# Rotary by a VectorE shuffle, reordered query heads, and value products moved, in a two-stack fp32 transformer kernel

**Profile.** One profiled execution on the slowest core, in us unless ns is written; L12 is line 12 of the kernel. 1 busy time (PEld: TensorE's weight loads), 2 busy tenths in 40 slices (PEclk: granted clock), 3 DMA queues, 4 the chain that ended last, 5 costly groups with the idle time before them and its releaser, 6 DMA issues.

```text
span 3439.4 us, 49065 instructions
## 1 busy us (share of the span) xinstructions
PE 3328.3 (97%) x17528; PEld 2846.8 (83%) x17528; DVE 1981.0 (58%) x2194; ACT 1640.6 (48%) x2243; POOL 502.1 (15%) x426
## 2 busy tenths in 40 slices
PE   6999999999999989999999999999969999999998
PEld 5888888888888778888888888888769889898897
DVE  4667654545444456667544444444556775667765
ACT  4444455555444444454455554443434464544643
POOL 4444500000000015445300000000001000020000
PEclk9999999999999999999999999999989999999998
DMA  5455554455555445555545545555533334343342
GB/s 195 170 172 185 172 177 168 165 177 169 193 194 192 169 162 177 177 177 175 179 161 175 171 171 184 192 193 183 179 135 130 123 126 151 138 158 123 120 145 98
DMA packets 155021, 567.22 MB, mean 165 GB/s; under 512 B 17296, under 2 KB 17344, under 8 KB 154368
## 3 DMA queue, kind: packets, MB, share of 16 engines
q1 hardware_dynamic: 153216, 555.81, 47.3%
q0 software_dynamic: 1680, 9.67, 0.8%
HBM read 563.32 MB, written 2.10 MB: 164 GB/s over the span
## 4 chain that ended last, share of the span: by engine, by line
PE 94%; DVE 3%; ACT 1%; issue 1%; DMA 1%; POOL 0%; DVEq 0%; ACTq 0%; POOLq 0%
PE acc L1431 22%; PE acc L1433 22%; PE acc L1432 22%; PE acc L1642 6%; PE acc L1644 6%; PE acc L1643 6%; PE work L1468 1%; DVE w_lo L913 1%; PE work L1494 1%; PE work L1720 1%; PE work L1721 1%; PE work L1691 1%; PE work L1621 1%; PE work L1622 1%; PE work L1623 0%
## 5 line engine op out<-in xcount | busy, mean ns | idle before, releaser
L913 DVE TENSOR_TENSOR w_lo<-raw,w_hi 128x1024 fp32r<-128x1024 f32 x1056 | 1407.9, 1343 | 1200.1 <-ACT w_hi L551 929.5
L551 ACT ACTIVATE w_hi<-raw 128x1024 fp32r<-128x1024 f32 x832 | 876.5, 1059 | 980.4 <-PE acc L1433 977.0
L1431 PE MATMUL acc<-w_hi,hT_hi 128*128 128x512 f32 x2816 | 1115.4, 396 | 0.0
L1433 PE MATMUL acc<-w_hi,hT_lo 128*128 128x512 f32 x2816 | 1099.2, 390 | 0.0
L1432 PE MATMUL acc<-w_lo,hT_hi 128*128 128x512 f32 x2816 | 1097.2, 390 | 0.0
L1433 PEld LDWEIGHTS acc<-w_hi,hT_lo 128*128 128x128 f32 x2816 | 529.2, 188 | 113.0
L1432 PEld LDWEIGHTS acc<-w_lo,hT_hi 128*128 128x128 f32 x2816 | 530.3, 188 | 106.4
L1431 PEld LDWEIGHTS acc<-w_hi,hT_hi 128*128 128x128 f32 x2816 | 529.9, 188 | 105.1
L565 ACT ACTIVATE w_hi<-raw 128x1024 fp32r<-128x1024 f32 x224 | 236.1, 1056 | 396.0 <-PE acc L1644 382.8
L1642 PE MATMUL acc<-h_hi,w_hi 128*128 128x272 f32 x1152 | 344.7, 299 | 0.0
L1644 PE MATMUL acc<-h_hi,w_lo 128*128 128x272 f32 x1152 | 333.2, 289 | 0.0
(11 more groups left out here) (314 smaller groups left out, 3598.9 us busy)
## 6 DMA issues: line engine op xcount, KB each, us to landing
raw<-weights SPq DMA_DIRECT2D x1056, 512.0 KB, 3.3
mat<-mats POOLq DMA_DIRECT2D x2, 1536.0 KB, 7.7
X<-x_in POOLq DMA_DIRECT2D x1, 2048.0 KB, 12.8
out<-out_rows SPq DMA_DIRECT2D x8, 256.0 KB, 2.3
par<-params POOLq DMA_DIRECT2D x2, 640.0 KB, 8.8
cst<-consts POOLq DMA_DIRECT2D x1, 872.0 KB, 5.8
cst<-consts POOLq DMA_DIRECT2D x1, 768.0 KB, 13.7
ropeC<-rope POOLq DMA_DIRECT2D x2, 256.0 KB, 8.8
```

What stands on the lines that cost most here:

```text
L551: act.activation(w_hi[:, slot, :], raw[:, slot, :], ACT.Copy).then_inc(hi_ready, 1)
L913: dve.tensor_tensor(w_lo[:, s % RING, :], raw[:, s % RING, :], w_hi[:, s % RING, :], ALU.subtract)\
L1431: pe.matmul(o, stat[0][:, kc, token], hi, start=(kc == 0), stop=False)
L1433: ins = pe.matmul(o, stat[1][:, kc, token], hi, start=False, stop=(kc == KC - 1))
```

**Starting point.**

- median of 3: 3442.09 us (3440.69 to 3442.84)
- profiled execution: 3441.07 us, span 3439.4 us
- TensorE (PE) busy: 3328.3 us, 97%
- VectorE (DVE) busy: 1981.0 us, 58%
- ScalarE (ACT) busy: 1640.6 us, 48%
- GpSimd (POOL) busy: 502.1 us, 15%
- chain that ended last: PE 94%, DVE 3%, ACT 1%
- mean granted TensorE clock: 0.987

**Reference program.**

```python
def _hybrid_layer(h, pos, w_in, ..., w_out, ln_post_g, ln_post_b):
    proj = h @ w_in
    (c_val, c_glu, c_gate, q, k, v, a_gate, r_x, r_gate) = jnp.split(proj, split_pts, axis=-1)
    ...                                     # convolution branch
    q = _partial_rotary(q.reshape(B, L, 16, 64), pos)      # 16 query heads
    k = _partial_rotary(k.reshape(B, L, 4, 64), pos)       # 4 key heads, 4 query heads on each
    v = v.reshape(B, L, 4, 64)
    att = _sliding_window_sink_attention(q, k, v, attn_sinks).reshape(B, L, 1024)
    y_attn = att * jax.nn.silu(a_gate)
    ...                                     # gated linear recurrence
    mixed = jnp.concatenate([y_conv, y_attn, y_lru], axis=-1) @ w_out
    return _layer_norm(DEEPNORM_ALPHA * h + mixed, ln_post_g, ln_post_b)

def _partial_rotary(x, pos):                # the first 16 of 64 features: 8 pairs (i, i + 8)
    ...
    rot = jnp.concatenate([x1 * cos - x2 * sin, x2 * cos + x1 * sin], axis=-1)
    return jnp.concatenate([rot, x[..., ROT_DIM:]], axis=-1)
```

**Patch.** The two partners of a rotary pair are 8 partitions apart, so VectorE swaps them by a shuffle within groups of 32 partitions; the sign moves into the table of sines. Query heads are reordered on the host so that a query tile holds one head of each of two neighbouring key heads: a key tile then serves as projected, and both its halves are used. Gates, sinks and output rows follow the same order. `keys` handles both key tiles at once after half 14. The value products of a query tile move from `at == 6` into the next tile's slot for scores, one half later, before the scores. ScalarE's copy of their result moves from `at == 4` to `at == 5`.

```diff
+PAIR = [i + 8 if i < 8 else i - 8 if i < 16 else i for i in range(32)]
...
-            def keys(l, g):
-
-                b = 2 * (g % 2)
-                dve.wait_ge(kv2_turned, 5 * l + g + 1)
-                dve.tensor_tensor(K2[:, g, :], work[:, b, 0:TOK], cst2[:, E_COS:E_COS + TOK], ALU.mult).then_inc(k2_ready, 1)
-                dve.tensor_tensor(rs2[:, :], work[:, b + 1, 0:TOK], cst2[:, E_SIN:E_SIN + TOK], ALU.mult).then_inc(k2_ready, 1)
-                dve.wait_ge(k2_ready, 12 * l + 3 * g + 2)
-                dve.tensor_tensor(K2[:, g, :], K2[:, g, :], rs2[:, :], ALU.add).then_inc(k2_ready, 1)
-                dve.wait_ge(k2_ready, 12 * l + 3 * g + 3)
+            def keys(l):
+
+                dve.wait_ge(tile_copied, 40 * l + MADE[KEY + 1])
+                x = PJ[:, KEY:KEY + 2, :]
+                cos, sin = (cst2[:, e:e + TOK].unsqueeze(1).to_broadcast([P, 2, TOK]) for e in (E_COS, E_SIN))
+                dve.stream_shuffle(K2[:, :, :], x, PAIR).then_inc(k2_ready, 1)
+                dve.tensor_tensor(Kc[:, :, :], x, cos, ALU.mult).then_inc(k2_ready, 1)
+                dve.wait_ge(k2_ready, 4 * l + 1)
+                dve.tensor_tensor(K2[:, :, :], K2[:, :, :], sin, ALU.mult).then_inc(k2_ready, 1)
+                dve.wait_ge(k2_ready, 4 * l + 3)
+                dve.tensor_tensor(K2[:, :, :], K2[:, :, :], Kc[:, :, :], ALU.add).then_inc(k2_ready, 1)
 
             def query(l, c):
                 n = 8 * l + c + 1
-                dve.wait_ge(q_rotated, n)
+                dve.wait_ge(tile_copied, 40 * l + MADE[QUERY + c])
 
                 if c:
                     dve.wait_ge(scored2, n - 1)
-                dve.tensor_tensor(Qr[:, :], work[:, 3, 0:TOK], cst2[:, E_SIN:E_SIN + TOK], ALU.mult).then_inc(q_ready, 1)
-                dve.wait_ge(q_ready, 2 * n - 1)
+                dve.stream_shuffle(Qr[:, :], PJ[:, QUERY + c, :], PAIR).then_inc(q_ready, 1)
+                dve.wait_ge(q_ready, 3 * n - 2)
+                dve.tensor_tensor(Qr[:, :], Qr[:, :], cst2[:, E_SIN:E_SIN + TOK], ALU.mult).then_inc(q_ready, 1)
+                dve.wait_ge(q_ready, 3 * n - 1)
                 dve.wait_ge(q_cos, n)
                 dve.tensor_tensor(Qr[:, :], Qr[:, :], Qc[:, :], ALU.add).then_inc(q_ready, 1)
...
-                if 13 <= g <= 16:
-                    keys(l, g - 13)
+                if g == 14:
+                    keys(l)
...
-                pe.matmul(work[:, b, 0:TOK], cst2[:, E_SEL + P * e:E_SEL + P * e + P], PJ[:, ch, :], start=True, stop=True)
-                pe.matmul(work[:, b + 1, 0:TOK], cst2[:, E_SELROT + P * e:E_SELROT + P * e + P], PJ[:, ch, :],
-                          start=True, stop=True).then_inc(kv2_turned, 1)
...
-                pe.matmul(work[:, 3, 0:TOK], cst2[:, E_ROT:E_ROT + P], PJ[:, QUERY + c, :], start=True, stop=True).then_inc(q_rotated, 1)
...
             def values(l, c):
...
-                v = slice(HD * (c // 2), HD * (c // 2) + HD)
                 for a in range(2):
+                    v = slice(HD * (2 * (c // 4) + a), HD * (2 * (c // 4) + a) + HD)
...
             def after(l, g):
-                if g == 9:
+                if g == 13:
 
                     pe.wait_ge(tile_copied, 40 * l + 4)
-                    turn_keys(l, 0)
-                    turn_keys(l, 1)
-                if g == 11:
-                    turn_keys(l, 2)
-                    turn_keys(l, 3)
-                if g == 13:
                     turn_values(l)
-                    rotate(l, 0)
                 c, at = divmod(g - ATT_START, ATT_STEP)
-                if 0 <= c < 8:
-                    if at == 0:
-                        scores(l, c)
-                    if at == 1 and c < 7:
-                        rotate(l, c + 1)
-                    if at == 5:
-                        turn_p(l, c)
-                    if at == 6:
-                        values(l, c)
+                if at == 0 and 1 <= c < 9:
+                    values(l, c - 1)
+                if at == 0 and 0 <= c < 8:
+                    scores(l, c)
+                if at == 5 and 0 <= c < 8:
+                    turn_p(l, c)
```

More of the change, by code:

```diff
@@ L81 @@
 ATT_START, ATT_STEP = 16, 7
-E_ID, E_ROT, E_SEL, E_SELROT = 0, P, 2 * P, 4 * P
-E_COS = 6 * P
+PAIR = [i + 8 if i < 8 else i - 8 if i < 16 else i for i in range(32)]
+E_ID = 0
+E_COS = P
 E_SIN = E_COS + TOK
@@ L260, in build_program @@
         mem.at = stack_base
-        K2 = mem.place("K2", [P, 4, TOK])
+        K2 = mem.place("K2", [P, 2, TOK])
+        Kc = mem.place("Kc", [P, 2, TOK])
         TT = mem.place("TT", [P, 4, TOK])
@@ L292, in build_program @@
         set2, prep, prep_exp, tile_ready = (sem("set2"), sem("prep"), sem("prep_exp"), sem("tile_ready"))
-        tile_copied, tile_added, kv2_turned, k2_ready = (sem("tile_copied"), sem("tile_added"), sem("kv2_turned"), sem("k2_ready"))
-        v2_copied, q_rotated, q_cos, q_ready = (sem("v2_copied"), sem("q_rotated"), sem("q_cos"), sem("q_ready"))
+        tile_copied, tile_added, v2_turned, k2_ready = (sem("tile_copied"), sem("tile_added"), sem("v2_turned"), sem("k2_ready"))
+        v2_copied, q_cos, q_ready = sem("v2_copied"), sem("q_cos"), sem("q_ready")
         scored2, attending, a_exp, normed, p_turned = (
@@ L525, in cos_part @@
                 pool.wait_ge(tile_copied, 40 * l + MADE[QUERY + c])
-                pool.wait_ge(q_ready, 2 * (8 * l + c))
+                pool.wait_ge(q_ready, 3 * (8 * l + c))
                 pool.tensor_tensor(Qc[:, :], PJ[:, QUERY + c, :], cst2[:, E_COS:E_COS + TOK], ALU.mult).then_inc(q_cos, 1)
@@ L785, in after @@
                 if g == 18:
-                    act.wait_ge(kv2_turned, 5 * (l + 1))
+                    act.wait_ge(v2_turned, l + 1)
                     act.activation(V2[:, 0:2, :], work[:, 0, :].rearrange("p (t n) -> p t n", t=2), ACT.Copy).then_inc(v2_copied, 1)
@@ L789, in after @@
                 c, at = divmod(g - ATT_START, ATT_STEP)
+                if at == 5 and 1 <= c < 9:
+                    copy_o(l, c - 1)
                 if at == 5 and 0 <= c < 8:
                     exps(l, c)
-                if at == 4 and 1 <= c < 9:
-                    copy_o(l, c - 1)
                 if at == 0 and 1 <= c < 9:
@@ L1652, in of_y @@
                 return PJr[:, Y_HI[kc], :], PJr[:, Y_LO[kc], :]
[L1654 to L1658, removed]
-                pe.matmul(work[:, b, 0:TOK], cst2[:, E_SEL + P * e:E_SEL + P * e + P], PJ[:, ch, :], start=True, stop=True)
-                pe.matmul(work[:, b + 1, 0:TOK], cst2[:, E_SELROT + P * e:E_SELROT + P * e + P], PJ[:, ch, :],
-                          start=True, stop=True).then_inc(kv2_turned, 1)
             def turn_values(l):
-                pe.wait_ge(k2_ready, 12 * (l + 1))
                 for ch in range(2):
@@ L1670, in turn_values, with scores @@
                         ins = pe.transpose(work[:, 0, 256 * t + ch * P:256 * t + ch * P + P], PJ[:, 2 + ch, o:o + P], ident2)
-                ins.then_inc(kv2_turned, 1)
-            def rotate(l, c):
-                pe.wait_ge(tile_copied, 40 * l + MADE[QUERY + c])
+                ins.then_inc(v2_turned, 1)
+            def scores(l, c):
+                pe.wait_ge(q_ready, 3 * (8 * l + c + 1))
                 if c == 0:
-                    pe.wait_ge(k2_ready, 12 * (l + 1))
-                else:
-                    pe.wait_ge(q_ready, 2 * (8 * l + c))
-                pe.matmul(work[:, 3, 0:TOK], cst2[:, E_ROT:E_ROT + P], PJ[:, QUERY + c, :], start=True, stop=True).then_inc(q_rotated, 1)
-            def scores(l, c):
-                pe.wait_ge(q_ready, 2 * (8 * l + c + 1))
-                if c == 0:
+                    pe.wait_ge(k2_ready, 4 * (l + 1))
                     pe.wait_ge(v2_copied, 2 * (l + 1))
-                g = c // 2
                 for a in range(2):
                     half = slice(HD * a, HD * a + HD)
-                    k = K2[half, g, :]
+                    k = K2[half, c // 4, :]
                     o = work[:, 1 + a, :]
@@ L1701, in turn_p @@
                 pe.wait_ge(o_copied, n)
-                if c < 7:
-                    pe.wait_ge(q_ready, 2 * (n + 2))
                 for a in range(2):
@@ L1937, in tiles_of, with head_pairs @@
     return w.transpose(3, 0, 2, 1, 4).reshape(-1, P, HALF)
+def head_pairs(v):
+    v = v.reshape(2, 2, 4, -1)
+    return v.transpose(0, 2, 1, 3).reshape(-1)
 def stack2_weights(w_in, w_out):
@@ L1944, in stack2_weights @@
     c_val, c_glu, c_gate, q, k, v, a_gate, r_x, r_gate = seg
+    q, a_gate = head_pairs(q), head_pairs(a_gate)
     cols = np.concatenate([k, v, q, c_val, c_glu, r_x, r_gate, a_gate, c_gate]).reshape(40, P)[IN_TILES]
-    rows = np.concatenate([np.arange(conv, conv + att), np.arange(conv + att, conv + att + lru), np.arange(conv)])
+    rows = np.concatenate([head_pairs(np.arange(conv, conv + att)), np.arange(conv + att, conv + att + lru), np.arange(conv)])
     out = tiles_of(w_out, rows, np.arange(D))
@@ L1956, in stack2_consts @@
```

(4 more changed lines are left out.)

**Predicted.** TensorE was taken to bound the kernel, with VectorE leading late in attention. Of 11.2 us saved a layer, 7.3 less a little were left, about 13 us in all: 3429 us, range 3420 to 3439.

**After the run.** Change in run time: -0.3%.

The changed kernel takes 3432.11 us (median of 8, 3428.99 to 3433.17) against 3441.94 us (median of 8, 3440.69 to 3444.34): 9.8 us less, ratio 0.997 with an interval of 0.9959 to 0.9981. The profiled execution took 3428.99 us, the fastest of the eight.

What follows compares the result with a forecast made beforehand.

Steps and rivals of the forecast that it cites:

- the saving: Second stack's projections: work taken from TensorE for keys, query rotations and value slots, 11.2 us a layer, 22.4 us for both.
- what VectorE takes back: Late in attention, where VectorE leads: 2.6 us of TensorE's saving not collected and 1.3 us of longer path a layer.
- less a little: Attention: scores come about 2.9 us later behind the value products, VectorE waits before its mask; small unsized deduction from 7.3 us.
- The saving on the keys: Two key slots a layer: selecting products at 0.47 us each, 3.8 us, plus the 0.7 us wait for the fourth key tile.
- The key steps of VectorE: VectorE's passes over keys: twelve short ones become four double ones, claimed to cost about even.
- The saving on the query rotations: Eight rotations a layer leave TensorE: 0.47 us each plus about 0.2 us to leave and enter the stream, 5.3 us.
- The merged value slots: Attention on TensorE: seven value slots folded into score slots save 0.2 us each, 1.4 us a layer.
- saving that isn't collected: Roughly three of eight periods, where VectorE leads: TensorE's 0.87 us a period is not gained, 2.6 us a layer.
- 1.3 of shuffles: Same three periods: the added query shuffles, 0.44 us each, lengthen VectorE's path by 1.3 us a layer.
- The feared loss: Rival: VectorE's stand before the mask eats the weight splits' slack, 35 us against 22.4 saved, about 3453 us; slower 0.05.

**Why the forecast held, and which of its terms did not.**

**The outcome and its main cause.** The kernel became 9.8 us faster (3441.94 to 3432.11 us); 3429 us, 13 us faster, had been forecast, with a range of 3420 to 3439. The main cause is the keys: eight fp32 products a layer that TensorE no longer makes, and the wait for VectorE that came with them. With this part of the change alone the kernel took 3435.64 us against 3442.80 in the same session, 7.2 us less. In the traces it brought the value turn (TensorE's transposes of the values, the first work of attention) forward by 4.7 us in a layer; with the eight products put back unused, 4.0 of these 4.7 us came back. Two layers give 9.4 us. All the rest of the change gives 2.1 us a layer in attention, from the value turn to the last feature sum, where the clock doesn't fall (246.43 us against 248.54), 4.2 us in all: about 1.2 us a layer for the value products' move, as attention took 247.60 us with it undone, and 0.9 us for the query swap, as it took 247.31 us with the swap back on TensorE.

**How much of the hit is luck.** The mechanism held: products taken from TensorE shorten the path, and VectorE takes a part back at the gate products. But two terms were off in opposite directions, the saving too large by 1.5 us a layer and what VectorE takes back too large by 1.0, so the net came out near the forecast in part by luck (6.8 us a layer in the traces; 7.3, "less a little", forecast). The measured 9.8 us lies 3 us under the forecast, and that gap is in none of its terms: in the profiled execution 1.5 us went to half clock, and the rest stays open (below).

**The saving on the keys** was forecast as 3.8 us of products and 0.7 us of waiting a layer. Measured between the layers: 4.0 and 0.7, each to some 0.3 us; in the first layer the value turn came 4.5 us nearer to the layer's second unit of weights. This term held. The products are true fp32 and each shifted the stream by 0.46 us, an fp32r product by 0.126 us. The Trainium skill, "FP8 and Floating Point Precision", TensorE Precision Notes, gives four passes through the array for true fp32; the trace agrees roughly, with 3.7 times the step. The key steps of VectorE were forecast as about even; they fell from twelve passes of 431 to 442 ns to four of 722 to 786 ns, some 2.2 us a layer less (an estimate from these durations), and nothing in the traces shows that it mattered.

**The saving on the query rotations** was forecast as 0.67 us for each of eight, 0.47 for the product and 0.2 for leaving and entering the stream. This step was wrong. The 0.47 us came from a slot of four products and held that entry already. A single rotation before stood between rows 0.71 us apart (2605.69 and 2606.40 us) where 0.25 is the pace, so it cost 0.46 us in all. The forecast counted the entry twice, 1.6 us a layer too much. The merged value slots were forecast at 0.2 us each and gave 0.18: the pace of an early period fell by 0.64 us, 0.46 of it the rotation. TensorE's saving was thus 3.7 for the rotations, 1.3 for the slots and 4.7 for the keys, 9.7 us a layer instead of 11.2.

**What VectorE takes back** was forecast as 3.9 us a layer, 2.6 of saving that isn't collected and 1.3 of shuffles. In place and kind this held, in size it was too dear: TensorE saved 5.0 us a layer in attention (3.7 and 1.3) and attention became 2.1 us shorter, so 2.9 us were taken back. Three of the eight periods did it, as forecast: they grew by 0.40, 0.56 and 0.04 us (first layer) where the others shrank by 0.64, which makes 1.9 us of saving not collected and 1.0 us of longer path. TensorE's idle time before the gate products of the recurrence grew from 5.1 to 7.8 us a layer. With the shuffle left out attention became 1.55 us a layer shorter (244.88 against 246.43), the wait for VectorE fell from 13.9 to 10.9 us over both layers, and the time fell to 3427.53 us. With the swap put back on TensorE the wait was 8.5 us as before the change, and the time 3431.24 us, none the worse. So for the queries the move from TensorE to VectorE was worth little: 7.4 us less work here, and 5.4 us more waiting there, which leaves 0.9 us a layer in the traces and nothing that the times show. All gate products write to one place, so every second one can't start before VectorE has read the result of the one just ahead of it, and VectorE comes to that behind its convolution taps, weight splits and, now, one pass more.

**The feared loss did not come, though its mechanism did.** It was feared that scores which come later behind the value products would hold VectorE up to 2.5 us in each of 14 periods and cost 35 us against 22.4 us saved. (From 3442 us that makes about 3455 us, not the 3453 us of the prediction.) VectorE stood for 31.1 us, 2.2 us a time, very near that. It cost nothing that can be seen: with the value products moved alone, the stand was 31.1 us and TensorE's wait before the gate products 8.5 us, as without it, and attention became 1.25 us shorter in the layer in which the clock held. The step that would have failed is the one from an idle engine to a longer path. With the move undone in the changed kernel the time was 3432.25 us, the same within the noise, and attention 1.2 us longer.

**What no term held: the clock.** After a wait before a gate product TensorE's granted clock sometimes falls from full (2.4 GHz) to half (1.2 GHz) for some 3 to 4 us. In the kernel with the keys alone it was 0.57 over the 4 us behind a wait of 2.14 us, and the pace 0.23 us a product instead of 0.126. In the kernel before a wait of 2.15 us before the same gate product was followed by no fall (its row of the timeline, and busy time over the stretch behind it, with the clock third from the end):

```profile
2727.84 0.70 PE L1734 MATMUL acc<-RC,mat 128*128 128x272 f32 x2 [2.15 <-DVE PJ L1206]
2727.80:2732.00 4.20, 4.16 (x31) 4.11 (x32) 2.08 (x5) 0.34 (x1) 0.00 (x0) 1.00 0.44 137
```

In one execution of the changed kernel the same gate product waited 2.90 us in both layers, and only in the second did the clock fall. In each of the seven kernels with a fall, attention of one layer was 1.5 us longer for each fall. Seven of eight profiled executions had a fall in attention; only the one of the kernel before had none. (A longer stretch at half clock, some 7 us between the two layers, stands in all eight alike; before and after it follows a wait of 7.6 us.) The Trainium skill, "TensorE: Matmul & The Clock Gate", What's actually happening, says that the monitor behind the gate runs freely and doesn't start with the kernel. The traces fit that: the same wait in the same place is followed by a fall at one time and by none at another. This is why single executions hide gains of 1 to 2 us here. Without a fall the changed kernel would be 9.4 + 4.2 = 13.6 us ahead; its profiled execution had one, and its span is 12.2 us ahead. The median is another 2.4 us behind that. Whether the longer waits make falls more frequent in the executions without a trace, or the first stack differs, stays open. The mean granted clocks hint at the former: 0.985 to 0.986 in all eight executions of the changed kernel, and 0.987 or 0.988 in 32 of 38 later executions of the kernel before.

**What to carry to other kernels.**

Where small products are wedged into a stream, a product's price is read from the rows on both sides of its slot, less the steady pace; that price holds the entry, which isn't added again. Before work is moved from the bounding engine to another, look for the stretch in which the other engine leads: what is moved there is paid twice, as saving not collected and as path. Removing work and its hand-over altogether, as for the keys, was collected in full; moving it, as for the queries, was not: 0.9 of 3.7 us a layer.

**What the runs showed of the hardware.**

The shuffle of 128x272 fp32 took 462 ns and that of 128x544 took 786 ns, beside 442 ns for an fp32 addition of 128x272. The Trainium skill, "VectorE: DVE Perf Modes", the perf-mode tier table, puts the shuffle and the fp32 `tensor_tensor` in the same lowest tier; the trace agrees but for 20 ns. The shuffle's line after, all 16 query passes (shortest, median and longest, ns):

```profile
L1143 DVE STREAM_SHUFFLE Qr<-PJ x16: 455/461/469, 2587.9 to 3217.9; 128x272 f32<-128x272 f32 x16
```

Not expected: half-clock stretches of some 3 to 4 us around waits of TensorE of only 1.6 to 2.9 us, with TensorE busy before and behind, at 1.5 us each, in seven of eight profiled executions.
